# The second round of experts moved into the loop of paired experts

## The chip, the core and the metric

One NeuronCore of a Trainium2 chip runs the whole program. The metric is the device time of one execution in microseconds (us); the kernel before took 1325.14 us, the median of 3 runs (1324.2 to 1325.58). The engines are TensorE (PE; PEld is its weight load), VectorE (DVE), ScalarE (ACT), GpSimd (POOL) and SyncE (SP), which issues nearly all DMAs here.

## The reference, cut to what matters

Two blocks of a model of width 1024 on 256 tokens. The change touches the last part, a mixture of 64 experts of which each token uses two; all 64 experts' weights (6 MiB each, float32) are read in any case.

```python
def hier_moe(x, w_group, b_group, w_expert, b_expert, w_gate, w_up, w_down):
    """Top-1 expert group, then top-2 experts within it; SwiGLU experts. x: (B,T,D)."""
    ...
    def run_block(args):
        xb, e = args
        h = jax.nn.silu(xb @ w_gate[e]) * (xb @ w_up[e])
        return h @ w_down[e]
```

The kernel computes, for each expert, up to 32 tokens (SLOTS) that are picked by a one-hot product, and adds the weighted result to the residual in PSUM. w_gate and w_up are 1024 x 512 for each expert, w_down is 512 x 1024.

## The kernel before, in words

The program is written engine by engine, with semaphores by hand. Up to about 426 us it runs the two blocks' attention parts, with projection weights streaming through a ring of six slots of 2 MiB in SBUF (`ring`, 128 partitions x 4096 float32 a slot). From then on it runs 16 rounds of 4 experts (GROUP = 4, ROUNDS = 16). In each round TensorE picks the tokens, computes gate and up of an expert (`gate_and_up`), and its down product (`down`), and at the end of the round adds all four to the output sum (`sum_round`).

Rounds come in three kinds. Rounds 0 and 1 are unrolled, an expert at a time (`expert_round(n, fixed=n)`). Rounds 2 to 14 run in a loop over pairs of experts (`paired_round`): experts e and e+1 lie in the two halves of the partitions, gate and up of a pair (`pair_gate_up`, 256 TensorE products in the trace) fill `hidden_pair_in`, and one down product (`down_of_pair`, 32 in the trace) serves both. Round 15 is unrolled again (`last_round`).

Memory for weights in flight: the six ring slots; `spare` (two slots) and `extra`/`qk` (two slots, right behind `spare`); `early_down` (one slot) and the four quarters of `late_down`. In the loop of pairs these are `first_set` (ring slots 0 to 3: the gate of a pair in 0 and 1, its up in 2 and 3), `second_set` (spare and qk) and `down_pair` (ring slots 4 and 5). `first_set` serves the pairs with q = 0, `second_set` those with q = 1.

SyncE alone sets the order of the loads: its program is a list of waits and DMAs, and a wait holds back all that is behind it. `hidden_taken(n)` waits until n experts' gate and up products are done, `down_taken(n)` until n experts' down products are done, `first_part_used` counts chunks of expert 0's gate and up, so that their slots are filled again piece by piece. `load_pair(e, q, frees)` issues gate, up and the two down loads of a pair, each behind its wait; `load_further_pairs` is SyncE's loop of them. `load_first_experts` (L750) fills all memory with experts 0 to 3 as the attention parts release it. Expert 3's down weights come in quarters (`load_late_down`).

`hidden_zeros` is a part of `early_down` that VectorE has to clear (L2185) before the first paired round, and that experts 2 and 6 used for their down weights before.

Of the kernel before, what the change touches and what calls it, by code (L numbers as in the profile page):

```python
# [199 lines left out]
def build(nc, t):  # L200

    where, const_cols = const_layout()
    with ExitStack() as ctx:
# [250 lines left out]
        second_gate_up_landed = [sem(f"second_gate_up_landed{i}") for i in range(GROUP)]  # L454
        second_down_landed = [sem(f"second_down_landed{i}") for i in range(GROUP)]
# [156 lines left out]
        def _(sp):  # L612
# [70 lines left out]

            def load_pair(e, q, frees):

                for name, k, free in (("w_gate_2", 0, frees[0]), ("w_up_2", 1, frees[1])):
                    free()
                    src = t[name][0, bass.ds(e, 2)].rearrange("e (p c) f -> (e p) (c f)", c=2 * KD)
                    sp.dma_start(weight_sets[q][:, k, :], src).then_inc(gate_up_landed[q], 16)
                frees[2]()  # L690
                for parity in range(2):
                    src = t["w_down_2"][0, bass.ds(e + parity, 1)].rearrange("e (f k) n -> f (e k n)", k=2 * 4)
                    sp.dma_start(down_pair[parity::2, :], src).then_inc(down_landed[parity], 16)  # L693
# [56 lines left out]
            def load_first_experts():  # L750
# [12 lines left out]
                gate_or_up("w_gate_2", 1, extra[:, 0, :], first_gate_up_landed[1])  # L763
                sp.wait_ge(gla_gated, 2)
                sp.wait_ge(out_in_psum, OUT0["g"] + TILES)
                gate_or_up("w_gate_2", 3, spare[:, 0, :], first_gate_up_landed[3])
# [6 lines left out]
                gate_or_up("w_up_2", 2, ring[:, 4, :], first_gate_up_landed[2])  # L773
# [4 lines left out]
            for part in range(4):  # L778
# [28 lines left out]
            def fifth_used():  # L807

                hidden_taken(6)()
                down_taken(6)()  # L810

            load_pair(8, 0, (hidden_taken(5), fifth_used, down_taken(8)))
# [535 lines left out]
        def _(dve):  # L1348
# [837 lines left out]
            with dve.Fori(2, ROUNDS - 1) as r:  # L2186
                paired_round(r)
# [49 lines left out]
        def _(pe):  # L2237
# [625 lines left out]
            def gate_up_of(n, i):  # L2863
# [3 lines left out]
                if n == 1 and i >= 2:  # L2867
                    return (extra, spare)[i - 2]
# [196 lines left out]
```

## Time and profile before

| | us |
|---|---|
| median of 3 runs | 1325.14 |
| lowest, highest | 1324.2, 1325.58 |
| the profiled execution | 1324.78 |
| its span, first to last instruction | 1322.9 |
| TensorE busy in it | 1054.4 |
| VectorE, ScalarE busy | 440.9, 271.5 |
| bytes moved by DMA | 463.93 MB |

The profile page gives busy times and slices of one execution; queries to its trace give windows (mean bandwidth and the clock granted to TensorE in a stretch), and the instructions of an engine in order of time with what they waited for. Idle time of an engine counts only where that engine sets the end.

### The profile page before, as it was taken

Reading aid. Unit: us, or ns where it says so; the run is one execution under the profiler, and the core shown is the slowest. Engines: PE = TensorE matmul, PEld = TensorE weight load, DVE = VectorE, ACT = ScalarE, POOL = GpSimd, SP = SyncE. Lnnn points to the kernel's source line nnn. Section 1 sums busy time; section 2 is a strip of 40 time slices with the busy share of each in tenths; the row PEclk is TensorE's granted clock in tenths of the full one; section 3 lists DMA queues with packets and bytes.
Section 4 is the critical chain, followed back from the end, with each engine's and each line's share of the span. In section 5 each row is a group of like instructions: output and inputs, shape, how many; then the busy total and the mean of one; then the engine's idle time right before and its main releaser. Section 6 shows DMA issues by size and latency. Waiting matters only on the chain.

```text
span 1322.9 us, 28883 instructions
## 1 busy us (share of the span) xinstructions
PE 1054.4 (80%) x12988; PEld 685.3 (52%) x12988; DVE 440.9 (33%) x928; ACT 271.5 (21%) x574; POOL 41.9 (3%) x38
## 2 busy tenths in 40 slices
PE   9999999999999865777485768658686866868685
PEld 6998778888877433343242434334342423434242
DVE  4798776688876211010110101111010101101021
ACT  5655353747562100000000000000000000000001
POOL 0000201002120000000000000000000000000000
PEclk9999999999999988898898988889797979879798
DMA  8572455325397999999999999999999999999996
GB/s 319 170 251 74 160 191 191 100 99 198 120 381 308 415 433 429 408 431 432 436 430 432 436 432 431 433 435 429 434 435 431 431 435 433 430 433 435 426 419 282
DMA packets 52842, 463.93 MB, mean 351 GB/s; under 512 B 6268, under 2 KB 15286, under 8 KB 38071
## 3 DMA queue, kind: packets, MB, share of 16 engines
q1 hardware_dynamic: 52000, 460.81, 83.9%
q10 hardware_dynamic: 790, 2.40, 0.5%
q8 instruction: 37, 0.61, 0.2%
q14 instruction: 15, 0.11, 0.0%
HBM read 462.15 MB, written 1.05 MB: 350 GB/s over the span
## 4 chain that ended last, share of the span: by engine, by line
PE 47%; DMA 41%; DVE 6%; SPq 2%; issue 2%; ACT 1%; POOL 0%; POOLq 0%; DVEq 0%; ACTq 0%
DMA second_set<-in_w_up 37%; PE bank L2276 17%; PE bank L2943 9%; PE bank L2853 8%; PE bank L2247 3%; PE bank L2824 2%; DMA ring<-in_w_up 2%; DMA ring<-in_w_down 2%; PE bank L2841 1%; SPq L693 1%; DVE ring_lo L1407 1%; PE bank L2323 1%; PE bank L2432 1%; PE bank L2340 1%; PE bank L2457 1%
## 5 line engine op out<-in xcount | busy, mean ns | idle before, releaser
L2853 PE MATMUL bank<-ring,early_down 128*64 128x512 f32 x832 | 209.7, 662 | 53.4 <-DVE early_down L2088 46.7
L2276 PE MATMUL bank<-ring_lo,xt_hi 128*128 128x512 f32 (+3 forms) x608 | 192.4, 385 | 1.1 <-DVE mixed_lo L1425 1.0
L2853 PEld LDWEIGHTS bank<-ring,early_down 128*64 128x64 f32 x832 | 67.8, 152 | 181.7 <-issue 150.9
L2956 PE MATMUL bank<-consts 128*32 128x32 f32 x52 | 7.5, 229 | 153.3 <-DMA second_set<-in_w_up 123.8
L1290 ACT ACTIVATE expert_area<-bank 128x128 f32<-128x128 f32 x64 | 15.1, 275 | 555.2 <-PE bank L2943 481.8
L2276 PEld LDWEIGHTS bank<-ring_lo,xt_hi 128*128 128x128 f32 x608 | 110.6, 188 | 21.9 <-issue 1.5
L2943 PE MATMUL bank<-second_set,expert_area 64*32 64x256 f32 x3328 | 120.0, 454 | 1.4 <-issue 1.4
L2943 PE MATMUL bank<-ring,expert_area 64*32 64x256 f32 x3328 | 101.8, 401 | 3.5 <-issue 3.5
L2086 DVE TENSOR_TENSOR early_down<-expert_area,bank 128x128 f32<-128x128 f32 x52 | 17.4, 374 | 242.2 <-ACT expert_area L1290 242.2
L2943 PEld LDWEIGHTS bank<-second_set,expert_area 64*32 64x32 f32 x3328 | 70.4, 127 | 45.6 <-issue 28.0
L2106 DVE COPY consts<-bank 64x512 f32<-64x512 f32 x26 | 18.0, 694 | 218.5 <-PE bank L2853 218.5
L2956 PEld LDWEIGHTS bank<-consts 128*32 128x32 f32 x52 | 4.2, 125 | 166.5 <-DMA second_set<-in_w_up 135.2
L2276 PE MATMUL bank<-ring_lo,xt_lo 128*128 128x512 f32 (+2 forms) x224 | 85.0, 379 | 0.0
L2943 PEld LDWEIGHTS bank<-ring,expert_area 64*32 64x32 f32 x3328 | 70.2, 113 | 26.7 <-issue 8.2
L1300 ACT COPY consts<-bank 64x512 f32<-64x512 f32 x26 | 15.0, 578 | 257.2 <-PE bank L2853 257.2
L2917 PE MATMUL bank<-consts,expert_area 128*128 128x512 f32 x120 | 55.1, 601 | 14.9 <-DVE consts L2106 12.8
L2929 PEld LDWEIGHTS bank<-consts,wide 128*64 128x64 f32 x1664 | 51.0, 138 | 9.9 <-issue 9.9
L1407 DVE TENSOR_TENSOR ring_lo<-ring,ring_lo 128x2048 fp32r<-128x2048 f32 (+3 forms) x30 | 50.6, 1709 | 10.4 <-ACT ring_lo L972 10.1
L2929 PE MATMUL bank<-consts,wide 128*64 128x64 f32 x1664 | 52.8, 224 | 0.0
L2077 DVE COPY expert_area<-bank 128x256 f32<-128x256 f32 x16 | 6.8, 424 | 134.3 <-PE bank L2816 134.3
L896 POOL TENSOR_TENSOR rstd<-var,power 128x1 f32<-128x1 f32 (+3 forms) x15 | 17.3, 1156 | 1061.8 <-DVE var L2210 898.7
L2917 PEld LDWEIGHTS bank<-consts,expert_area 128*128 128x128 f32 x120 | 21.6, 189 | 48.5 <-issue 48.5
(363 smaller groups left out, 1401.4 us busy)
## 6 DMA issues: line engine op xcount, KB each, us to landing
ring<-in_w_down SPq DMA_DIRECT2D x60, 2048.0 KB, 17.0
ring<-in_w_gate SPq DMA_DIRECT2D x13, 4096.0 KB, 27.0
ring<-in_w_up SPq DMA_DIRECT2D x13, 4096.0 KB, 36.2
second_set<-in_w_gate SPq DMA_DIRECT2D x13, 4096.0 KB, 29.0
second_set<-in_w_up SPq DMA_DIRECT2D x13, 4096.0 KB, 38.2
ring<-in_w_gate SPq DMA_DIRECT2D x6, 2048.0 KB, 13.4
ring<-in_w_up SPq DMA_DIRECT2D x6, 2048.0 KB, 14.6
ring<-in_moba_w_kv SPq DMA_DIRECT2D x4, 2048.0 KB, 8.4
```

The lines of the kernel that those rows point to most:

```text
L896: nc.gpsimd.tensor_tensor(rstd[:, a:a + w], var[:, a:a + w], power[:, 0:w], ALU.pow).then_inc(rsqrt_done, 1)
L1290: nc.scalar.activation(act_g_pair[of], hidden_pair_in[of][:, 0:P], ACT.Silu).then_inc(silu_done, 1)
L1407: last = nc.vector.tensor_tensor(lo, w, hi.bitcast(F32), ALU.subtract)
L2086: nc.vector.tensor_tensor(own[:, of, :, :, of], *gate_up, ALU.mult).then_inc(hidden_ready, 1)
L2106: nc.vector.tensor_copy(expert_out[64 * q:64 * q + 64, 512:1024], pair_down_in[64:128, :]).then_inc(down_drained_dve, 2)
L2247: last = nc.tensor.transpose(tr_bank[n % 2][0:cols, P * i:P * i + rows], x, ident[0:rows, 0:rows])
L2276: last = nc.tensor.matmul(dst, x, w[:, c, :], start=(piece == 0 and c == 0 and n == 0), stop=(piece == 1 and c == per - 1 and n == 2))
L2824: last = nc.tensor.matmul(hidden_in[SLOTS * j:SLOTS * j + SLOTS, :], picked[:, c, SLOTS * i:SLOTS * i + SLOTS], both[:, :, c, j, :], start ...
L2853: last = nc.tensor.matmul(pair_down_in[64 * half:64 * half + 64, :], turned, down_pair[:, at:at + 512], start=(k == 0), stop=(k == 7))
L2917: nc.tensor.matmul(final_sum[tile][half][:], back[:, P * tile:P * tile + P], expert_out[:, 512 * half:512 * half + 512], start=False, stop ...
L2929: last = nc.tensor.matmul(bank[c // 8][64 * parity:64 * parity + 64, 64 * (c % 8):64 * (c % 8) + 64], rows[:, tile, c % 8, :, c // 8], slo ...
L2943: last = nc.tensor.matmul(hidden_pair_in[parity][SLOTS * j:SLOTS * j + SLOTS, :], picked_pairs[rows, c, SLOTS * q:SLOTS * q + SLOTS], both ...
```

## The change

Round 1 is no longer unrolled: the loops of TensorE, ScalarE and VectorE over paired rounds begin at 1 instead of 2, and SyncE loads experts 4 to 7 as two pairs. For that, round 0 uses other slots: gate and up of expert 0 stay in ring slots 0 and 1, those of expert 1 move to slots 2 and 3, their down weights lie in slots 4 and 5, expert 2 uses `spare` and `early_down`, expert 3 `extra` and `late_down`. The loads of the first experts keep their places in SyncE's list except for the names. The eight pieces that refill slots 0 and 1 while expert 0 is computed now hold the gate weights of experts 4 and 5. Counts of semaphores shift accordingly.

```diff
                 gate_or_up("w_gate_2", 0, ring[:, 0, :], first_gate_up_landed[0])
                 projected("w_in_2", 4)
-                down(0, ring[:, 2, :], first_down_landed[0])
+                gate_or_up("w_gate_2", 1, ring[:, 2, :], first_gate_up_landed[1])
...
-                gate_or_up("w_up_2", 3, spare[:, 1, :], first_gate_up_landed[3])
+                gate_or_up("w_up_2", 2, spare[:, 1, :], first_gate_up_landed[2])
...
-                gate_or_up("w_up_2", 1, extra[:, 1, :], first_gate_up_landed[1])
+                gate_or_up("w_up_2", 3, extra[:, 1, :], first_gate_up_landed[3])
...
                 down(1, ring[:, 5, :], first_down_landed[1])
-                gate_or_up("w_gate_2", 2, ring[:, 3, :], first_gate_up_landed[2])
+                gate_or_up("w_up_2", 1, ring[:, 3, :], first_gate_up_landed[1])
                 load_late_down(0)
                 projected("w_out_2", 1)
                 gate_or_up("w_up_2", 0, ring[:, 1, :], first_gate_up_landed[0])
-                gate_or_up("w_up_2", 2, ring[:, 4, :], first_gate_up_landed[2])
+                down(0, ring[:, 4, :], first_down_landed[0])
...
-                at = slice(1024 * part, 1024 * part + 1024)
-                for k, name in enumerate(("w_gate_2", "w_up_2")):
-                    sp.dma_start(ring[:, k, at], t[name][0, 4].rearrange("(p c) f -> p (c f)", c=KD)[:, at]).then_inc(
-                        second_gate_up_landed[0], 16)
+                for k in range(2):
+                    at = slice(SLOT * k + 1024 * part, SLOT * k + 1024 * part + 1024)
+                    sp.dma_start(first_set[:, 0, at], pair_of("w_gate_2", GROUP)[:, at]).then_inc(gate_up_landed[0], 16)
                 if part == 2:
                     load_late_down(2)
-            down_taken(1)()
-            down(5, ring[:, 2, :], second_down_landed[1])
             hidden_taken(2)()
-            for k, name in enumerate(("w_gate_2", "w_up_2")):
-                gate_or_up(name, 6, extra[:, k, :], second_gate_up_landed[2])
+            sp.dma_start(first_set[:, 1, :], pair_of("w_up_2", GROUP)).then_inc(gate_up_landed[0], 16)
             down_taken(2)()
-            down(4, ring[:, 5, :], second_down_landed[0])
-            hidden_taken(3)()
-            for k, name in enumerate(("w_gate_2", "w_up_2")):
-                gate_or_up(name, 5, ring[:, 3 + k, :], second_gate_up_landed[1])
-            down_taken(3)()
-            down(6, early_down[:], second_down_landed[2])
-            hidden_taken(4)()
-            for k, name in enumerate(("w_gate_2", "w_up_2")):
-                gate_or_up(name, 7, spare[:, k, :], second_gate_up_landed[3])
-            down_taken(5)()
-            down(7, ring[:, 5, :], second_down_landed[3])
...
-            load_pair(8, 0, (hidden_taken(5), fifth_used, down_taken(8)))
-            load_pair(10, 1, (hidden_taken(8), hidden_taken(7), down_taken(10)))
-            load_further_pairs(3 * GROUP, ROUNDS - 4)
+            load_down_pair(GROUP)
+            load_pair(GROUP + 2, 1, (hidden_taken(3), hidden_taken(4), down_taken(6)))
+            load_further_pairs(2 * GROUP, ROUNDS - 3)
...
             expert_round(0, 0, taken=True)
-            expert_round(1, 1)
             nc.vector.memset(hidden_zeros, 0.0)
-            with dve.Fori(2, ROUNDS - 1) as r:
+            with dve.Fori(1, ROUNDS - 1) as r:
                 paired_round(r)
...
-            for n in range(2):
-                expert_round(n, fixed=n)
+            expert_round(0, fixed=0)
             pe.wait_ge(routing_ready, 1)
             most = pe.value_load(largest[0:1, 0:1], min_val=0, max_val=SEQ)
-            with pe.Fori(2, ROUNDS - 1) as r:
+            with pe.Fori(1, ROUNDS - 1) as r:
                 paired_round(r)
```

`load_down_pair(e)` and `pair_of(name, e)` are the two statements that `load_pair` already had, under names of their own.

## Rows read from the trace of the kernel before

**Rows 1.** The page: GB/s in 40 slices of 33 us; the chain that ended last.

```profile
GB/s 319 170 251 74 160 191 191 100 99 198 120 381 308 415 433 429 408 431 432 436 430 432 436 432 431 433 435 429 434 435 431 431 435 433 430 433 435 426 419 282
...
PE 47%; DMA 41%; DVE 6%; SPq 2%; issue 2%; ACT 1%; POOL 0%; POOLq 0%; DVEq 0%; ACTq 0%
DMA second_set<-in_w_up 37%; PE bank L2276 17%; PE bank L2943 9%; PE bank L2853 8%; PE bank L2247 3%; PE bank L2824 2%; DMA ring<-in_w_up 2%; DMA ring<-in_w_down 2%; PE bank L2841 1%; SPq L693 1%; DVE ring_lo L1407 1%; PE bank L2323 1%; PE bank L2432 1%; PE bank L2340 1%; PE bank L2457 1%
```

**Rows 2.** Windows: from:to, length, then busy us of each engine; last GB/s.

```profile
core 0: us, PE busy (x) PEld busy (x) DVE busy (x) ACT busy (x) POOL busy (x), PEclk, DMA share, GB/s
400.00:480.00 80.00, 66.11 (x731) 43.84 (x733) 28.07 (x91) 14.98 (x29) 1.08 (x2) 0.96 0.96 390
480.00:537.50 57.50, 39.43 (x660) 21.40 (x654) 8.94 (x23) 3.55 (x11) 0.00 (x0) 0.88 1.01 432
537.50:545.00 7.50, 2.85 (x40) 1.11 (x44) 0.69 (x1) 0.58 (x1) 0.00 (x0) 0.73 0.92 341
```

**Rows 3.** SyncE's timeline: start us, duration us, line, what is issued.

```profile
414.65 0.80 SPq L670 DMA_DIRECT2D ring<-in_w_up  x2
...
436.65 0.33 SPq L670 DMA_DIRECT2D qk<-in_w_gate  x1
...
449.73 0.33 SPq L670 DMA_DIRECT2D spare<-in_w_gate  x1
...
538.77 1.12 SPq L693 DMA_DIRECT2D ring<-in_w_down  x2
```

**Rows 4.** TensorE's timeline, round 0 (start us, us, line, tiles, [idle before]).

```profile
431.20 1.93 PE L2841 MATMUL bank<-ring,consts 128*32 128x256 f32 x32 [1.15 <-DVE consts L2096]
...
446.04 3.64 PE L2824 MATMUL bank<-spare,expert_area 128*32 128x256 f32 x64
...
453.84 3.67 PE L2917 MATMUL bank<-consts,expert_area 128*128 128x512 f32 x8 [1.08 <-DVE consts L2101]
457.35 3.73 PE L2806 MATMUL bank<-consts,wide 128*128 128x128 f32 x32
```

**Rows 5.** TensorE's timeline, first paired products (round 2).

```profile
513.31 0.44 PE L2956 MATMUL bank<-consts 128*32 128x32 f32 x2 [7.80 <-DMA ring<-in_w_up]
513.68 5.34 PE L2943 MATMUL bank<-ring,expert_area 64*32 64x256 f32 x127
520.02 3.69 PE L2943 MATMUL bank<-ring,expert_area 64*32 64x256 f32 x128 [1.00 <-issue]
526.21 0.37 PE L2943 MATMUL bank<-ring,expert_area 64*32 64x256 f32 x1 [2.51 <-issue]
...
529.15 9.56 PE L2853 MATMUL bank<-ring,early_down 128*64 128x512 f32 x32 [2.20 <-DVE early_down L2088]
```

**Rows 6.** TensorE's timeline, the next paired round (round 3).

```profile
568.13 4.06 PE L2929 MATMUL bank<-consts,wide 128*64 128x64 f32 x128
...
573.51 7.14 PE L2943 MATMUL bank<-ring,expert_area 64*32 64x256 f32 x256
...
583.22 7.09 PE L2853 MATMUL bank<-ring,early_down 128*64 128x512 f32 x32 [2.20 <-DMA ring<-in_w_down]
```

**Rows 7.** DMA queues that moved anything in 560 to 1270 us: packets, MB.

```profile
q1 hardware_dynamic: 11215, 306.70, 100.3%
q10 hardware_dynamic: 2, 0.00, 0.0%
```

**Rows 8.** Windows: TensorE's granted clock (PEclk, third from the end).

```profile
527.00:530.00 3.00, 0.85 (x2) 0.32 (x4) 1.70 (x4) 0.00 (x0) 0.00 (x0) 0.56 0.99 426
...
571.00:583.00 12.00, 8.87 (x300) 6.51 (x296) 2.81 (x8) 0.45 (x2) 0.00 (x0) 1.00 1.01 437
```

**Rows 9.** Loads issued in 400 to 440 us: median us from issue to landing.

```profile
ring<-in_w_up SPq DMA_DIRECT2D x2, 2048.0 KB, 10.5
```

**Rows 10.** VectorE's timeline: first picked tokens of round 1, and the clearing.

```profile
459.34 0.69 DVE L2071 TENSOR_TENSOR expert_area<-bank,pick_gain 128x512 f32<-128x512 f32 x1 [5.11 <-PE bank L2806]
...
497.87 0.48 DVE L2185 MEMSET early_down<- 128x512 f32 x1 [0.17 <-issue]
```

More of the change, by code:

```diff
@@ L453, in build @@
         first_part_used = sem("first_part_used")
-        second_gate_up_landed = [sem(f"second_gate_up_landed{i}") for i in range(GROUP)]
-        second_down_landed = [sem(f"second_down_landed{i}") for i in range(GROUP)]
         gate_up_landed = [sem(f"gate_up_landed{i}") for i in range(2)]
@@ L682, in load_expert, with pair_of, load_down_pair @@
                 down(e, ring[:, 4 + parity, :], down_landed[parity])
+            def pair_of(name, e):
+                return t[name][0, bass.ds(e, 2)].rearrange("e (p c) f -> (e p) (c f)", c=2 * KD)
+            def load_down_pair(e):
+                for parity in range(2):
+                    src = t["w_down_2"][0, bass.ds(e + parity, 1)].rearrange("e (f k) n -> f (e k n)", k=2 * 4)
+                    sp.dma_start(down_pair[parity::2, :], src).then_inc(down_landed[parity], 16)
             def load_pair(e, q, frees):
@@ L687, in load_pair @@
                     free()
-                    src = t[name][0, bass.ds(e, 2)].rearrange("e (p c) f -> (e p) (c f)", c=2 * KD)
-                    sp.dma_start(weight_sets[q][:, k, :], src).then_inc(gate_up_landed[q], 16)
+                    sp.dma_start(weight_sets[q][:, k, :], pair_of(name, e)).then_inc(gate_up_landed[q], 16)
                 frees[2]()
-                for parity in range(2):
-                    src = t["w_down_2"][0, bass.ds(e + parity, 1)].rearrange("e (f k) n -> f (e k n)", k=2 * 4)
-                    sp.dma_start(down_pair[parity::2, :], src).then_inc(down_landed[parity], 16)
+                load_down_pair(e)
             def projected(name, b):
@@ L1307, in expert_rounds @@
                         drain_down(base + r, i)
-            expert_rounds(2, 0)
-            with act.Fori(2, ROUNDS - 1) as r:
+            expert_rounds(1, 0)
+            with act.Fori(1, ROUNDS - 1) as r:
                 for q in range(2):
@@ L2865, in gate_up_of @@
                 if n == 0:
-                    return (ring[:, 0:2, :], extra, ring[:, 3:5, :], spare)[i]
-                if n == 1 and i >= 2:
-                    return (extra, spare)[i - 2]
-                if n == 1:
-                    return ring[:, 3 * (i % 2):3 * (i % 2) + 2, :]
+                    return (ring[:, 0:2, :], ring[:, 2:4, :], spare, extra)[i]
                 return ring[:, 2 * (i % 2):2 * (i % 2) + 2, :]
@@ L2875, in down_of @@
                 if n == 0:
-                    return (ring[:, 2, :], ring[:, 5, :], early_down, late_down)[i]
-                if n == 1:
-                    return (ring[:, 5, :], ring[:, 2, :], early_down, ring[:, 5, :])[i]
+                    return (ring[:, 4, :], ring[:, 5, :], early_down, late_down)[i]
                 return ring[:, 4 + i % 2, :]
+            pieces_of_first = 16 * (8 + 1)
+            paired_loads = (pieces_of_first + 32 * (ROUNDS - 3), 32 * (ROUNDS - 2))
             def expert(n, i, fixed=None, unsignalled=0):
@@ L2887, in expert @@
                     pe.wait_ge(first_gate_up_landed[i], 32)
[L2888 to L2889 removed]
                 else:
[L2891 removed]
+                    pe.wait_ge(gate_up_landed[i % 2], 64 * (n - (ROUNDS - 1)) + (paired_loads[i % 2] + 32 * (i // 2) + 32
                                                                            - 32 * unsignalled * (i % 2)))
@@ L2902, in expert @@
                     pe.wait_ge(first_down_landed[i], 64 if i == 3 else 16)
-                elif fixed == 1:
-                    pe.wait_ge(second_down_landed[i], 16)
                 else:
-                    pe.wait_ge(down_landed[i % 2], 32 * (n - 2) + (16 * (i // 2) + 16 - 16 * unsignalled * (i % 2)))
+                    pe.wait_ge(down_landed[i % 2], 32 * (n - 1) + (16 * (i // 2) + 16 - 16 * unsignalled * (i % 2)))
                 if i:
@@ L2952, in paired_round @@
                 for q in range(2):
-                    pe.wait_ge(gate_up_landed[q], 32 * (n - 2) + 32)
+                    pe.wait_ge(gate_up_landed[q], 32 * (n - 1) + (32, pieces_of_first)[q == 0])
                     if q == 0:
@@ L2962, in paired_round @@
                     for landed in down_landed:
-                        pe.wait_ge(landed, 32 * (n - 2) + (16 * q + 16))
+                        pe.wait_ge(landed, 32 * (n - 1) + (16 * q + 16))
                     down_drained(GROUP * n + 2 * q)
```

10 lines of the change are left out of this document (2 added, 8 removed).

## The prediction

> **What bounds the kernel now.** I read the page's slices first [rows 1]: each of the 40 slices is 33 us, and from the fifteenth (463 us) to the last but one the core's DMA engines move 408 to 436 GB/s, after 381, 308 and 415; the chain that ended last is DMA for 41% and PE for 47%, of which the biggest DMA entry is the wait for the paired experts' weights. So from about 400 us the time is bytes over bandwidth, and TensorE waits for weights in every later round. Nothing that TensorE, VectorE or ScalarE does there is worth anything, unless it leaves the DMA engines without queued work. The question about this change is therefore: does the queue run dry at other places than before, and for how long?
>
> Next the windows [rows 2]. Between 400 and 480 us the engines moved 390 GB/s x 80 us = 31.2 MB, then 432 GB/s. Between 537.5 and 545 they moved only 341 GB/s: against 432 that is 91 x 7.5 / 432 = 1.6 us lost. The queue was empty there. The bookkeeping says why: from 400 us until then SyncE had issued 27 portions of 2 MiB (56.6 MB, counted from the code); 31.2 MB were moved by 480, 57.5 us x 432 GB/s = 24.8 MB by 537.5, and the last 0.6 MB take until 538.8 us. The next load was issued at 538.77 [rows 3], when the slow first paired down product had ended (529.15 + 9.56 = 538.71 [rows 5]). A load issued at the moment the queue empties costs 1.6 us: that is the start-up of the flow. So the shortage of such a gap is (issue time - moment the queue is empty + 1.6 us), if positive. No later slice before the last rounds shows such a dip [rows 1].
>
> **The change part by part.**
>
> Before round 0 nothing changes in the queue: the same number of 2 MiB loads hang on the same waits in the same order; only names and slots are exchanged. One moved load matters: expert 0's down weights now stand in second place behind its up weights, both issued from 414.65 us [rows 3], and are needed at 431.2 us [rows 4] (before, second place held a load that only expert 2 used). The two loads that stood there took 10.5 us to land as their median, a mean of two [rows 9]. If the first had needed only 2.1 MB / 0.432 = 4.9 us, the second took 16.1 us and landed at 430.8 (at equal times it landed at 425.2). So it is there in time: cost 0, covered by expert 0's own gate and up products; a later landing would be paid one for one through the step costed below. The eight small pieces stay eight, of the same 512 KB, on the same waits, but hold gate weights of two experts.
>
> From there the order differs. Before, round 1's twelve loads of 2 MiB were released one by one, the last of them only by expert 4's down product. After: the pair's up load at the wait that row 436.65 ends, its two down loads and the next pair's gate at the two expert products that follow, and that pair's up at 449.73 [rows 3]. All are released earlier than they can be moved, so the queue stays full; but the next portion, the down weights of experts 6 and 7, waits for the end of experts 4 and 5's down product (down_taken(6)), and behind that wait on SyncE stand the gate and up loads of experts 8 and 9, though their slots are free earlier. Issued from 400 us until then: 15 x 2.097 = 31.46 MB. 31.2 are moved at 480.0, so the queue is empty at 480.6 us. This is the number to beat: the first paired down product has to end by about 479.
>
> When does it end? TensorE's round 0 is untouched: its sum of the round ends at 453.84 + 3.67 = 457.5 and the pick products begin at 457.35 [rows 4]. Paired picks take 4.06 us [rows 6], to 461.4, and in that row's round gate and up begin 1.3 us later (573.51 - 568.13 - 4.06), an upper bound since a load may end that gap: here at 462.7. Their weights are there: 18.9 MB lie ahead of and in the up load, which leave the queue at about 451.5 us (the 12.3 MB from there to 31.2 take 28.5 us), 11 us ahead; landing may lag behind that by all of these before it costs anything. Warm and unhindered, gate and up take 7.14 us, then 2.5 us pass to the down product, which takes 7.09 [rows 6]: 479.6.
>
> But **the first pass through the loop's code is not unhindered**. In the kernel before TensorE ran 127 products of the first paired gate and up, stood 1.0 us, ran 128, stood 2.5 us, and ran the last one; these stops say "issue", no semaphore ends them [rows 5]. No later pass has them, and in 560 to 1270 us no instruction packet is moved at all [rows 7]: the loop stays loaded. So the stops are the fetching of code, in blocks of 128 product-and-load pairs, 256 instructions. From entering a block to executing the next took 520.02 - 513.31 = 6.7 us and 526.21 - 520.02 = 6.2 us, with the DMA engines full of weights. The last of the unrolled single experts takes 453.84 - 446.04 = 7.8 us for 96 pairs [rows 4], slower than blocks arrive; paired picks and gate and up run 128 pairs in 4.06 and 3.6 us, faster than they arrive.
>
> The trace shows stops of 1.0 and 2.5 us at block borders. The Trainium skill, "Runtime: NRT & Kernel Launch" (Instruction fetch mechanics), says instead that the sequencer fetches the next block of 256 instructions while it works on one, and that a border's cost is mostly hidden. By that rule the down product ends at 479.6 and the sum is -1.0 us (the rival "not slower"); by the rows it is what follows. The size of the block agrees with the distance between the stops, the hiding doesn't.
>
> Before, TensorE stood 7.8 us waiting for weights ahead of these products, and the queue held out until 538.8, so of the stops and the slow clock only 1.6 us remained. After, it arrives with its weights landed, and the stops are on the path. Their place: the removed round is 426 pairs and 9 waits, 861 instructions = 3 x 256 + 93, so block borders move 46 pairs later in the loop: to pick 48 and to gate-and-up 45 and 173 (an estimate, from the borders at 127 and 255). With 6.4 us a block: pick 48 is entered at 457.35 + 48 x 0.0317 = 458.9; product 45 would be reached at 464.0 but its block is there at 465.3; 128 products x 27.9 ns later, at 468.9, it stands until 471.7; the remaining 82 end at 474.0. Plus 2.5 us: the down product begins at 476.6.
>
> Its duration has two ends: 7.09 us at 2.4 GHz [rows 6], 9.56 us in the first paired round [rows 5], where the granted clock had fallen to 0.56 in 527 to 530 us, 1.2 GHz for most of it, after stops much like these; in a round without stops it stayed 1.00 [rows 8]. I take 9.56: the nearest row is the first pass. It ends at 486.1 (at 7.09: 483.7).
>
> The shortage is 486.1 - 480.6 + 1.6 = 7.1 us (warm 4.7). The old gap of 1.6 us at 538.8 goes: 12.6 MB are issued at about 486 and flow from 487.7 for 29 us, to 517; pair 6 ends well before: with its up load landed by about 486, gate and up of 7.1 us, one stop of 2.5, the 2.5 us between and a down product of up to 9.6 us give some 508. The memset of the zeros, 0.48 us, moves ahead of the first paired round; VectorE idles 5.11 us ahead of its first picked tokens there [rows 10], so it costs 0 (0.5 us without that cover). ScalarE's loops only shift their bounds: 0. That TensorE does round 1 in fewer products saves nothing, since the queue sets the pace.
>
> Sum: -1.6 + 7.1 = +5.5 us. The profiled execution took 1324.78 us (span 1322.9), 0.36 below the median of 1325.14; on the median: **1330.7 us**.
>
> **The rivals.**
>
> Warm: as forecast, but the clock stays up: -1.6 + 4.7 = +3.1, 1328.3 us. For it: the stops (1.3 and 2.8 us) alternate with full-speed work. Against: in the kernel before similar stops sufficed.
>
> Not slower: the code is there in time, because TensorE comes with blocks in hand. Then the down product ends at 479.6, the shortage is 0.6 us, and -1.6 + 0.6 = -1.0 gives 1324.1 us. It decides at an end before 479: any block that takes over some 4 us from entry to use makes a stop. For it: no stop in round 0. Against: 6.2 and 6.7 us.
>
> Both gaps: pair 6 is late too and the queue runs dry a second time at 517: +5.5 + 1.6 = 1332.3 us. It needs pair 6 to be 7 us later than reckoned.
>
> The change doesn't do what it says to the queue: the queue empties at some other point and for the 1.6 us that it did before, and the time stays 1325.1 us. For it speaks that bytes and pace are the same; against it, that the emptying at 480.6 follows from counted bytes.
>
> **How the numbers follow.** Forecast 0.45, warm 0.24, not slower 0.15, both gaps 0.05, no difference 0.07, and 0.04 for a gain over 0.2% of which no row tells (with no gap at all the sum is -1.6, still within). The estimate of the borders is part of the forecast's width: with others the down product would end 3 us earlier to 2 us later. A measurement of this kernel can tell about 0.2%, 2.65 us, from no change: the forecast, both gaps and 0.14 of the warm case count as slower, 0.64; the rest of it, not slower and no difference stay within, 0.32; 0.04 is faster. The range goes from 1324.0, the not-slower case, to 1333.0, a second gap or a slow tail of gate and up.
>
> **What would show it.** Right: windows with a dip of the GB/s near 480 to 488 us worth some 7 us and none at 540; SyncE's first issue of two down loads for experts 6 and 7 at about 486; stops named "issue" of over 1 us at about products 45 and 173 of the first paired gate and up; clock below 1 after 472. Wrong: a down product that ends before 480, stops that are missing, or a queue that was emptied before 480.6 because pair loads move faster than 432 GB/s.

## The result and the profile after

The changed kernel takes 1329.7 us, the median of 7 runs (1328.21 to 1330.44), against 1325.14 us before: the ratio is 1.0033 (95% interval 1.0023 to 1.0043), so it is 0.33% slower, about 4.4 us. A second set of 7 runs of the same kernel on another occasion gave 1329.67 us, ratio 1.0034 (1.0023 to 1.0045). The profiled execution took 1328.21 us (span 1326.4), that of the second set 1329.69 (span 1327.8); the kernel before, 1324.78 (span 1322.9).

The page of the changed kernel, with the lines that [rows 1] shows of the kernel before: the GB/s of 40 equal slices of 33 us, and the chain that ended last.

```profile
GB/s 324 165 250 75 158 190 190 100 102 202 119 373 322 426 339 432 430 437 432 432 434 431 433 434 431 435 432 432 436 429 433 435 431 434 433 430 435 428 427 281
...
PE 48%; DMA 40%; DVE 6%; issue 2%; SPq 2%; ACT 1%; POOL 0%; DVEq 0%; POOLq 0%; ACTq 0%
```

The fifteenth slice (464 to 497 us) fell from 433 to 339 GB/s, and the seventeenth rose from 408 to 430: one hole in the flow of weights was opened, a smaller one closed. After it the slices have 427 to 437 GB/s, before the change 419 to 436. Windows of the changed kernel, to be read against [rows 2] (from:to, length, then busy us of each engine, granted clock, DMA share, GB/s):

```profile
400.00:480.00 80.00, 66.91 (x939) 44.92 (x939) 28.24 (x91) 13.27 (x27) 1.08 (x2) 0.98 0.96 393
480.00:490.00 10.00, 10.00 (x194) 5.44 (x198) 0.69 (x1) 0.58 (x1) 0.00 (x0) 0.96 0.41 136
490.00:537.50 47.50, 36.27 (x564) 18.32 (x542) 6.07 (x14) 1.47 (x5) 0.00 (x0) 0.89 1.00 433
537.50:545.00 7.50, 0.00 (x0) 0.00 (x0) 0.69 (x1) 0.58 (x1) 0.00 (x0) 0.82 1.02 441
```

In 480 to 490 us the DMA engines moved 136 GB/s while TensorE was busy for all 10 us. The hole cost (1 - 136 / 433) x 10 = 6.9 us; in the second profile the same window shows 80 GB/s:

```profile
480.00:490.00 10.00, 10.00 (x148) 4.89 (x152) 0.69 (x1) 0.58 (x1) 0.00 (x0) 0.87 0.26 80
```

That is 8.2 us. The old hole (341 GB/s in 537.5 to 545) is gone. What ended the hole is on SyncE's timeline (start us, us, line, what is issued), beside [rows 3]:

```profile
449.69 0.33 SPq L696 DMA_DIRECT2D second_set<-in_w_up  x1
485.44 1.12 SPq L690 DMA_DIRECT2D ring<-in_w_down  x2
486.94 0.35 SPq L696 DMA_DIRECT2D ring<-in_w_gate  x1
487.39 0.46 SPq L696 DMA_DIRECT2D ring<-in_w_up  x1
509.25 1.22 SPq L690 DMA_DIRECT2D ring<-in_w_down  x2
```

Nothing is issued between 449.69 and 485.44 us, and then twelve megabytes at once. And TensorE's timeline (start, us, line, operands, idle time before it and what ended that) shows what SyncE waited for; [rows 5] has the same work in the kernel before:

```profile
457.41 4.06 PE L2905 MATMUL bank<-consts,wide 128*64 128x64 f32 x128
...
462.44 1.52 PE L2919 MATMUL bank<-ring,expert_area 64*32 64x256 f32 x46
465.07 3.69 PE L2919 MATMUL bank<-ring,expert_area 64*32 64x256 f32 x128 [1.11 <-issue]
471.28 2.77 PE L2919 MATMUL bank<-ring,expert_area 64*32 64x256 f32 x82 [2.52 <-issue]
473.98 0.44 PE L2799 MATMUL bank<-consts,expert_area 128*128 128x128 f32 x2
476.62 8.78 PE L2836 MATMUL bank<-ring,early_down 128*64 128x512 f32 x32 [2.20 <-DVE early_down L2072]
485.33 0.25 PE L2932 MATMUL bank<-consts 128*32 128x32 f32 x2
```

Two stops that no semaphore ends, of 1.11 and 2.52 us, stand after 46 and after 174 of the 256 gate and up products, and the down product is slow at 8.78 us (7.09 in a later round [rows 6]). SyncE's load follows its end by 0.04 us.

The records of the DMAs give, for each kernel, the time at which a certain number of bytes had been moved. The lead or lag between two kernels read this way is used below; for the changed kernel, in us behind the kernel before:

| MB moved (time before, us) | first profile | second profile |
|---|---|---|
| 100 (467) | -0.3 | -0.4 |
| 130 (537), behind the new hole | +6.4 | +7.6 |
| 145 (574), behind the old one | +4.2 | +5.5 |
| 430 (1233), the last round | +4.0 | +5.3 |
| 460 (1303) | +3.5 | +4.8 |

The loss is made in one place, about a third of it comes back at once, and from there to 1230 us nothing changes.

### The profile page after: what moved, and what is told of

Its sections match the earlier page's. It is cut to its first block, busy times and chain, and to the rows that moved or that the text cites. A ratio compares the mean times of both kernels' runs of the same rounds, so it can differ in the third digit from the quotient of the medians.

```text
span 1326.4 us, 29499 instructions
## 1 busy us (share of the span) xinstructions
PE 1038.7 (78%) x13280; PEld 683.6 (52%) x13280; DVE 438.6 (33%) x920; ACT 268.1 (20%) x567; POOL 41.9 (3%) x38
## 4 chain that ended last, share of the span: by engine, by line
PE 48%; DMA 40%; DVE 6%; issue 2%; SPq 2%; ACT 1%; POOL 0%; DVEq 0%; POOLq 0%; ACTq 0%
DMA second_set<-in_w_up 37%; PE bank L2259 17%; PE bank L2919 9%; PE bank L2836 8%; DMA ring<-in_w_down 3%; PE bank L2230 3%; PE bank L2807 2%; SPq L690 1%; DVE ring_lo L1391 1%; PE bank L2824 1%; PE bank L2306 1%; PE bank L2415 1%; PE bank L2323 1%; PE bank L2440 1%; DVE early_down L2072 1%
## 5 line engine op out<-in xcount | busy, mean ns | idle before, releaser
L2836 PEld LDWEIGHTS bank<-ring,early_down 128*64 128x64 f32 x896 | 70.5, 143 | 188.2 <-issue 157.1
L2919 PE MATMUL bank<-ring,expert_area 64*32 64x256 f32 x3584 | 105.8, 391 | 3.6 <-issue 3.6
L2919 PEld LDWEIGHTS bank<-second_set,expert_area 64*32 64x32 f32 x3584 | 73.9, 123 | 42.1 <-issue 21.4
L2919 PEld LDWEIGHTS bank<-ring,expert_area 64*32 64x32 f32 x3584 | 73.8, 110 | 29.5 <-issue 8.3
L2905 PEld LDWEIGHTS bank<-consts,wide 128*64 128x64 f32 x1792 | 54.9, 138 | 10.6 <-issue 10.6
L2905 PE MATMUL bank<-consts,wide 128*64 128x64 f32 x1792 | 56.8, 224 | 0.0
L2109 DVE TENSOR_TENSOR expert_area<-bank,pair_gain 128x512 f32<-128x512 f32 x28 | 19.4, 692 | 92.5 <-PE bank L2905 92.5
```

Of the source, the lines that this page charges most:

```text
L2109: nc.vector.tensor_tensor(picked_pairs[:, 8 * half:8 * half + 8, :], bank[half][:].rearrange("p (c s) -> p c s", c=8), gains.to_broadcast( ...
L2836: last = nc.tensor.matmul(pair_down_in[64 * half:64 * half + 64, :], turned, down_pair[:, at:at + 512], start=(k == 0), stop=(k == 7))
L2905: last = nc.tensor.matmul(bank[c // 8][64 * parity:64 * parity + 64, 64 * (c % 8):64 * (c % 8) + 64], rows[:, tile, c % 8, :, c // 8], slo ...
L2919: last = nc.tensor.matmul(hidden_pair_in[parity][SLOTS * j:SLOTS * j + SLOTS, :], picked_pairs[rows, c, SLOTS * q:SLOTS * q + SLOTS], both ...
```

## The experiments

The theory: time is bytes at some 433 GB/s, plus the time for which the DMA queue is empty. The change makes it empty at 480 us, because SyncE's next loads hang on the first paired down product, and the code fetches and the low clock make that product end late. To tell apart were: whether the hole is the loss at all, whether it is the order of SyncE's waits or TensorE's lateness, whether the stops are code, what makes them long, and whether the wait between gate and up and the down product lowers the clock. The kernel before, run beside them, was at 1324.83 to 1324.98 us each time.

| kernel | median us | ratio to before (95%) |
|---|---|---|
| changed, again | 1329.67 | 1.0034 (1.0023 to 1.0045) |
| gate weights ahead of the wait (e1) | 1324.87 | 1.0000 (0.9991 to 1.0009) |
| code moved by 47 pairs (e2) | 1330.23 | 1.0039 (1.0025 to 1.0053) |
| wait filled with products (e3) | 1326.58 | 1.0015 (1.0004 to 1.0027) |
| the same, second set | 1327.79 | 1.0020 (1.0011 to 1.0030) |
| TensorE 4 us late (e4) | 1333.14 | 1.0062 (1.0048 to 1.0076) |
| kernel before with e1's order, other exit (e5) | 1331.59 | 1.0050 (1.0037 to 1.0063) |
| empty queue during the first pass (e6) | 1331.41 | 1.0043 (1.0029 to 1.0058) |
| e1 with e5's exit (e7) | 1330.18 | 1.0038 (1.0026 to 1.0050) |
| e1 with a third exit (e8) | 1328.69 | 1.0036 (1.0023 to 1.0049) |

### Every step from the wait on, 4 us later

```diff
             expert_round(0, fixed=0)
+            fill(9)          # 9 products of 128 x 256 whose result is overwritten
             pe.wait_ge(routing_ready, 1)
```

> The changed kernel with nine more products on TensorE between round 0 and the loop (about 4.1 us, into a bank that is idle then, once): everything in the first paired round comes 4 us later, nothing else changes. Theory A: the gap in the loads grows by the same 4 us (the next loads are issued at about 489.5 instead of 485.4) and so does the time: 1333.8 us, ratio 1.0065. Rival B (the end doesn't hang on that gap): less than 1 us more.

Measured: 1333.14 us, against an expected 1333.8. The filler took 4.05 us on TensorE's timeline (18 products in the trace):

```profile
457.49 4.05 PE L2928 MATMUL bank<-consts 128*128 128x256 f32 x18
```

SyncE's next issue is as much later, 489.48 us instead of 485.44:

```profile
489.48 1.12 SPq L690 DMA_DIRECT2D ring<-in_w_down  x2
```

From the hole to 1230 us the bytes are 3.9 to 4.2 us behind the changed kernel's first profile. So the end of the first paired down product sets the time one for one, and there is no slack in front of it. That this end moved by the filler's own 4 us is partly chance. The filler also moves the code, so that the stops came after 28 and 156 products, and what followed the second one differs from the changed kernel:

```profile
475.27 4.51 PE L2919 MATMUL bank<-ring,expert_area 64*32 64x256 f32 x100 [3.34 <-issue]
482.35 7.09 PE L2836 MATMUL bank<-ring,early_down 128*64 128x512 f32 x32 [2.20 <-DVE early_down L2072]
```

The down product began 5.7 us later, but took 7.09 us instead of 8.78, and so it ended 4.0 us later.

### The hole closed by the order of the loads alone

```diff
-                        used = hidden_taken(...)
-                        load_pair(e, q, (used, used, down_taken(e)))
+                        hidden_taken(...)()
+                        sp.dma_start(weight_sets[q][:, 0, :], pair_of("w_gate_2", e))...
+                        down_taken(...)()
+                        load_down_pair(...)      # of pair e - 2
+                        sp.dma_start(weight_sets[q][:, 1, :], pair_of("w_up_2", e))...
```

The down weights of the last looped pair are then loaded behind the loop.

> The changed kernel with another order on SyncE: the gate load of the next pair goes ahead of the wait for the last pair's down product, then the two down loads, then the up load (gate, down, up instead of down, gate, up, in the whole loop). Same loads, same memory, same products. Theory A (the changed kernel loses its time because the queue is empty from about 480 to 487 us, until the first paired down product ends): the gate load of experts 8 and 9 is issued at about 474 and keeps the engines busy for 9.7 us, to about 490, so neither a gap near 480 nor one near 540 is left; 6.9 us less than the changed kernel, some 1322.8 us, 0.9983 of the kernel before, faster than both. Rival B (what is lost is lost to the paired form of round 1's loads, or is given back by later waits): the gap closes and the time stays at about 1329.7, ratio 1.003. Rival C (the new order makes down loads late in every round): above 1331.

Measured: 1324.87 us, 4.8 less than the changed kernel and the same as the kernel before, but 2 us more than expected. Its SyncE rows in the stretch:

```profile
474.88 0.35 SPq L725 DMA_DIRECT2D ring<-in_w_gate  x1
486.23 1.51 SPq L690 DMA_DIRECT2D ring<-in_w_down  x2
487.84 0.53 SPq L728 DMA_DIRECT2D ring<-in_w_up  x1
```

And its windows:

```profile
480.00:490.00 10.00, 10.00 (x172) 5.14 (x177) 0.69 (x1) 0.58 (x1) 0.00 (x0) 0.96 1.00 431
537.50:545.00 7.50, 6.85 (x152) 3.81 (x156) 0.69 (x1) 0.58 (x1) 0.00 (x0) 1.00 1.00 433
1235.00:1240.00 5.00, 2.49 (x39) 1.00 (x43) 0.69 (x1) 0.58 (x1) 0.00 (x0) 1.00 0.74 256
```

TensorE was no faster here: stops of 0.17 and 2.52 us, 82 products behind them in 4.46 us, a down product of 8.78 us that ended at 486.05:

```profile
470.24 4.46 PE L2926 MATMUL bank<-ring,expert_area 64*32 64x256 f32 x82 [2.52 <-issue]
477.27 8.78 PE L2843 MATMUL bank<-ring,early_down 128*64 128x512 f32 x32 [2.20 <-DVE early_down L2079]
```

Yet the hole is gone, since one load of 4 MB stands ahead of the wait. The bytes run 6.9 to 7.2 us ahead of the changed kernel from 500 to 1230 us, and from 550 us on some 3.0 us ahead of the kernel before. So the loss of the change is the queue's, through SyncE's order; TensorE's lateness counts only because loads whose slots were free (gate and up of experts 8 and 9) stood behind a wait for something else. The two missing microseconds are a new hole at 1235 to 1240 us: (1 - 256 / 432) x 5 = 2.0 us. Of the lead over the kernel before 1.6 us are left behind it. The medians show none of that: e1's is 1.5 us above its profiled execution (1323.37 us), that of the kernel before 0.4.

### The stops: code, and why they are long

The first kernel moves the code: the warming products ahead of the loop are cut into four times as many, which adds 47 pairs of instructions in front and changes none of the loop's work.

```diff
-                for _ in range(n):
-                    nc.tensor.matmul(score_bank[0][:], warm_in[:, 0:P], warm_in[:, P:P + 512], ...)
+                for k in range(4 * n + (2 if n == 9 else 0)):    # 128 columns each
+                    nc.tensor.matmul(score_bank[0][:, ...], warm_in[:, 0:P], warm_in[:, ...], ...)
```

> The changed kernel with 47 more product-and-load pairs at the very start of TensorE's code (the products that keep it busy there are cut into four each, same time), so that the borders of the code blocks in the loop lie where they lay in the kernel before: at pick 1, and at about products 127 and 255 of gate and up. Theory A with the block model (some 6.4 us from entering a block to the next one's first product): the weights' products begin at 463.9 instead of 462.4, stops of about 2.8 us before products 127 and 255, the down product ends 2.5 to 3 us later, at about 488, and the time is 2.5 to 3 us more: 1332.5 us, ratio 1.0055. Rival D (the stops follow the loop's entry or the weights, not the place in the code): stops remain at 46 and 174, the time stays 1329.7.

Measured: 1330.23 us. The code borders lie 47 products earlier: the stop at 174 is now at 127, the next one, which lay behind the 256 products, at 255, and the one at 46 has left them:

```profile
462.74 3.68 PE L2920 MATMUL bank<-ring,expert_area 64*32 64x256 f32 x127
468.13 3.69 PE L2920 MATMUL bank<-ring,expert_area 64*32 64x256 f32 x128 [1.71 <-issue]
474.05 0.40 PE L2920 MATMUL bank<-ring,expert_area 64*32 64x256 f32 x1 [2.24 <-issue]
...
477.06 9.26 PE L2837 MATMUL bank<-ring,early_down 128*64 128x512 f32 x32 [2.20 <-DVE early_down L2072]
```

That the stops belong to places in the code, 256 instructions apart, is thereby shown. The size of the effect was missed: the down product ended at 486.32, 0.9 us later and not 2.5 to 3, and the time is 0.5 us more. A whole block was reached in 5.4 us (468.13 - 462.74) and 5.9 us (474.05 - 468.13) here, against 6.2 us in the changed kernel (471.28 - 465.07).

The second kernel empties the queue around the same code, by holding back the loads of experts 6 and 7:

```diff
-            load_pair(GROUP + 2, 1, (hidden_taken(3), hidden_taken(4), down_taken(6)))
+            load_pair(GROUP + 2, 1, (hidden_taken(6), hidden_taken(6), down_taken(6)))
```

> The changed kernel, but the gate and up loads of experts 6 and 7 wait until the first paired gate and up products are done, so that the queue is empty from about 461 to 472 us while TensorE fetches the loop's code. Theory A with the code model (a stop is a fetch of code that queues behind the weights in the DMA engines): the second stop, at product 174, vanishes or falls below 0.5 us, the one at 46 shrinks; the gate and up products end some 2.5 us earlier. The time grows all the same, since the queue is empty for longer: about 11 us of gap instead of 6.9, near 1333.5. Rival G (the stops come from entering the loop, not from the full queue): both stops stay, 1.1 and 2.5 us.

Its windows around the first paired gate and up and the down product:

```profile
460.00:463.00 3.00, 2.21 (x78) 1.84 (x80) 1.22 (x4) 0.00 (x0) 0.00 (x0) 1.00 0.25 104
463.00:469.00 6.00, 6.00 (x230) 4.92 (x222) 0.00 (x0) 0.00 (x0) 0.00 (x0) 1.00 0.02 5
474.00:477.00 3.00, 3.00 (x10) 1.21 (x8) 0.00 (x0) 0.00 (x0) 0.00 (x0) 0.50 1.19 513
```

TensorE's timeline in them:

```profile
462.28 7.69 PE L2919 MATMUL bank<-ring,expert_area 64*32 64x256 f32 x256
469.90 0.44 PE L2799 MATMUL bank<-consts,expert_area 128*128 128x128 f32 x2
472.54 8.78 PE L2836 MATMUL bank<-ring,early_down 128*64 128x512 f32 x32 [2.20 <-DVE early_down L2072]
```

With 5 GB/s on the DMA engines the same 256 products ran without a stop, in 7.69 us (7.14 in a later round [rows 6]). The code is at the same place and was fetched for the first time here too: the instruction queue's packets start at 461.19, 464.61 and 468.31 us, 3.4 and 3.7 us apart, where in the changed kernel they start at 462.67 and 468.79, 6.1 us apart. In both a packet takes 1.0 to 1.2 us once it moves. So what makes the stops is the full DMA queue: behind the weights a block of code arrives every 6 us and without them in under 4, while TensorE runs through one in 3.6. As 3.4 and 3.7 us are about TensorE's own pace here, the run gives only an upper bound for the fetch without weights. The Trainium skill, "Runtime: NRT & Kernel Launch" (Instruction fetch mechanics), has the cost of a border mostly hidden. That agrees with the empty queue of this run and not with the full one of the changed kernel, where the two borders cost 1.11 and 2.52 us.

The time, 1331.41 us, is 2 us less than expected but above the changed kernel's, as it must be for a kernel whose queue stands empty for longer. Against the changed kernel the bytes are 10.9 us behind at 100 MB, and 3.5 to 3.6 us behind after the next loads, which went out 4.1 us earlier than there (481.36).

### The low clock of the down product

In the run above the granted clock fell to 0.50 in 474 to 477 us, that is to the lower of its two levels, 1.2 GHz, with no stop before: the down product took its 8.78 us all the same. TensorE had stood 2.2 us for VectorE ahead of it. So I filled that wait, in each paired round for its first pair, with four products whose result is overwritten:

```diff
+                        fill(4)          # behind the turning of the weights, if q == 0
```

> The changed kernel with four more products into a bank that is idle then, between gate and up of a first pair (q = 0) and its down product, where TensorE waits 2.2 us for the hidden values: the clock should not fall. Their results are overwritten by the down product. Theory A: the first paired down product takes 7.1 instead of 8.8 us and ends 1.7 us earlier, at about 483.7; the time falls by 1.7 us to 1328.0, ratio 1.002. Rival E (the clock falls all the same, since the stops of the code come before): the down product stays at 8.8 us or more, time 1329.7.

Measured: 1326.58 us, 3.1 less than the changed kernel; the intervals of the two ratios overlap (1.0004 to 1.0027 and 1.0023 to 1.0045). The profiled execution took 1328.54 us, though, almost as long as the changed kernel's, so the median's gain cannot be read from it. It shows this:

```profile
470.99 4.29 PE L2919 MATMUL bank<-ring,expert_area 64*32 64x256 f32 x82 [3.34 <-issue]
475.21 0.56 PE L2799 MATMUL bank<-consts,expert_area 128*128 128x128 f32 x2
475.61 1.89 PE L2928 MATMUL bank<-consts 128*128 128x256 f32 x8
477.98 7.09 PE L2836 MATMUL bank<-ring,early_down 128*64 128x512 f32 x32 [0.48 <-DVE early_down L2072]
```

The down product went at full speed, as expected, but the 82 products after the second stop took 4.29 us instead of 2.77, and the down product ended at 485.07, only 0.3 us ahead of the changed kernel. A second set of runs has another profile:

> The same kernel as e3_filled_wait, for a second profile: in the first one the tail of 82 gate-up products was slow (4.29 us) and the down product fast (7.09 us), so that the down product ended only 0.3 us earlier than in the changed kernel, while the median time was 3 us less. If the median time comes of the wait, a usual execution has SyncE's issue of pair 6's down weights 1.5 to 3 us ahead of the changed kernel's 485.44 to 486.74 us, and the time is again 1326 to 1327.5 us. If not, the issue lies within 0.5 us of it and the time at 1329 to 1330 us.

Measured: 1327.79 us over 10 runs, between the two expectations (1326 to 1327.5 and 1329 to 1330), and the profiled execution again well above the median, 1329.8 us: stops of 1.74 and 2.51 us, 82 products in 4.46 us, down product 7.09 us, issue at 486.39. An execution near the median was not profiled. The tail differs between executions of the unfilled kernel too: 2.77 us in the first profile and 4.07 in the second:

```profile
470.95 4.07 PE L2919 MATMUL bank<-ring,expert_area 64*32 64x256 f32 x82 [2.79 <-issue]
```

The first paired round of two profiles alone would show little: e4, with the same wait of 2.20 us unfilled, has 7.09 us too. The later rounds show more, as each has the same wait ahead of its first down product. In e3's two profiles, with the wait filled, all 28 first down products took 7.09 us. In the changed kernel's two, 10 of 28 took 8.60 to 8.79 us and 18 took 7.09, all after 2.20 to 2.29 us of waiting. So the wait is not enough to bring the clock down, but with it filled the product behind it was never slow. The low clock was not gone from the round: in e3, 18 of the 28 second down products, after an unfilled wait of 1.91 us, took 8.78 us, and in the changed kernel 2 of 28. The medians of e3's two sets lie 3.1 and 1.9 us below the changed kernel's; how filling the wait makes that, where the profiles show some 0.3 us of it at the hole, stays open.

### The same order in the kernel before, and at the exit

If the hole is all, the kernel before, whose own hole is at 538.8 us [rows 2, 3], must gain by the same order. To avoid e1's hole at 1236 us, in this kernel and in e7 the gate and up loads of expert 60 were put ahead of the down weights of experts 58 and 59 at the loop's exit:

```diff
+            hidden_taken(e - 2)()
+            for k, name in enumerate(("w_gate_2", "w_up_2")):        # expert 60
+                gate_or_up(name, e, ring[:, k, :], gate_up_landed[0])
             down_taken(e - 2)()
             load_down_pair(e - 2)                                    # experts 58, 59
```

> The kernel before (round 1 unrolled), with the loads of the paired loop in the order gate, down, up from pair 10 on and expert 60's loads ahead at the exit. Theory A: its gap of 1.6 us at 538.8 closes and nothing else moves: 1323.5 us, ratio 0.9988. If then the changed kernel in the same order (e7) has the same time within 0.6 us, the paired form of round 1 is worth nothing by itself, and the whole difference between before and after is the gap. Rival B (round 1 in pairs is faster or slower by itself): e5 and e7 differ by 2 us or more.

> As e1_gate_first, and at the loop's exit the gate and up loads of expert 60 also go ahead of the wait for the last pair but one (there the queue was empty for some 2 us in e1: 256 GB/s in 1235 to 1240 us). Theory A: 1.9 us less than e1's 1324.87, so 1323.0 us, ratio 0.9985: the queue is never empty from about 427 us on. Rival F (the end hangs on the last experts' products, not on their loads): no change against e1, ratio 1.000.

Both missed, by 7 and 8 us: 1330.18 us for the changed kernel in this form (e7) and 1331.59 us for the kernel before (e5). Their difference of 1.4 us lies between what the first expectation gives for its two sides (0.6 or less, 2 or more). Up to 1230 us they did as expected. In e5 the hole at 538.8 us is filled (430 GB/s in 537.5 to 545) and its bytes are 1.8 to 2.1 us ahead of the kernel before from 574 to 1230 us, those of e7 2.5 to 2.9 us: with the hole closed in both, the two kernels are only some 0.7 us apart there. But both lost far more behind the loop. The window 1260 to 1270 us of e7; the kernel before moved 399 GB/s there:

```profile
1260.00:1270.00 10.00, 9.03 (x34) 3.06 (x31) 1.75 (x7) 0.58 (x1) 0.00 (x0) 0.87 0.27 87
```

The same window of e5:

```profile
1260.00:1270.00 10.00, 7.70 (x28) 2.77 (x30) 0.00 (x0) 0.00 (x0) 0.00 (x0) 0.70 0.22 92
```

The down product of experts 58 and 59, on which all slots of the last round hang, began at 1258.64 in e7, 9.0 us after e1's 1249.62: two loads of 2 MB ahead of its weights pushed these back (a median of 19.3 us from issue to landing, 10.1 in e1), and when the queue emptied at 1260 us nothing could be issued until that product had ended. The two products, e1's first:

```profile
1249.62 10.06 PE L2843 MATMUL bank<-ring,early_down 128*64 128x512 f32 x32 [3.18 <-issue]
...
1258.64 9.02 PE L2843 MATMUL bank<-ring,early_down 128*64 128x512 f32 x32 [10.90 <-issue]
```

From 1230 us to the end e7 lost 6 us to e1, and e5 10 us to the kernel before.

The last kernel writes the exit in a third way: one gate load ahead of the down weights of 58 and 59, and slots of their own for gate and up of experts 62 and 63, so that those are issued early.

> e1 (gate weights of expert e, then the wait and the down weights of e-2, then up weights of e, in every paired round from round 1) with the loop's exit written the same way: down weights of pair 58 go out behind only one gate load, and gate and up weights of the last two experts have buffers of their own, so that none of them waits for another expert's products. Theory (the time is the bytes at some 433 GB/s plus the time for which the queue is empty; e7 lost its 6 us because two whole loads stood ahead of pair 58's down weights): no stretch after 427 us with the queue empty except a start-up at 1236 us that is hidden by the gate load; e1's 1.9 us at 1235:1240 come back, 1322.9 us, ratio 0.9985. Rival: the exit's order can't be won because any load ahead of pair 58's down weights delays them by its own length and the empty stretch appears later, at 1260:1270, as in e7: 1325 us or more.

Measured: 1328.69 us; the rival's side of it (1325 or more), by half of the rival's mechanism: the load ahead does delay the down weights, but no empty stretch follows. The queue holds out, as the theory wanted (410 GB/s at 1235 to 1240, 411 at 1260 to 1270, last weights moved at about 1307 us), and the weights are moved some 1.3 us earlier than e1's. TensorE ends later, as its timeline shows:

```profile
1254.20 9.96 PE L2851 MATMUL bank<-ring,early_down 128*64 128x512 f32 x32 [7.45 <-issue]
...
1317.18 1.51 PE L3010 MATMUL bank<-consts,tmp 32*128 32x256 f32 x16 [0.75 <-DVE consts L2161]
```

Windows of the same kernel near the end:

```profile
1290.00:1300.00 10.00, 10.00 (x48) 3.48 (x50) 0.69 (x1) 0.00 (x0) 0.00 (x0) 0.54 1.02 433
1310.00:1315.00 5.00, 3.85 (x76) 2.08 (x72) 0.69 (x2) 0.28 (x1) 0.00 (x0) 1.00 0.00 0
```

The down product of 58 and 59 began 4.6 us later than in e1, and TensorE's last product ended 5.9 us later (1318.69 against 1312.79), with no wait for a load in between, all 10 us busy in 1290 to 1300 at a clock of 0.54 (0.67 in e1), and no weights moved from 1310 on. So behind the loop TensorE's work from that down product on, 60 to 65 us in the kernels profiled, is a second bound beside the bytes: one load ahead of those down weights had TensorE end 5.9 us later, two in e7 6.6 us, there with up to 1.64 us of waiting for weights in between. The theory of bytes and holes alone is wrong for the last 80 us. None of these kernels beats the kernel before.

## Why the prediction was right

Forecast were 1330.7 us (1325.14 + 5.5 is 1330.6), 5.5 us above the kernel before; measured are 1329.7, and some 4.5 us. The path is the one forecast: the queue runs empty at 480 us because SyncE's loads hang on a late first paired down product. Single steps were missed, and some of the agreement is luck. Step by step:

- **Expert 0's down weights are in time.** Right: issued at 414.98, they took 12.4 us to land, so until 427.4, and their product began at 431.16 us.
- **The queue is empty at 480.6 us.** Right: 393 GB/s to 480 us against the 390 taken over from [rows 2], and 0.3 to 0.4 us earlier at 100 MB, so about 480.2 us.
- **Place and length of the stops.** Right: after 46 and 174 products (forecast 45 and 173), 1.11 and 2.52 us (forecast 1.3 and 2.8); down product at 476.62 (476.6). e2 shows that the place is the code's, and e6 that the length is the full queue's. That the 82 products behind the stops ran at full speed, as forecast, is luck: of the seven profiles with stops at these places only the first one of the changed kernel has it (2.77 us), the other six have 4.07 to 4.46. The rival "not slower" (code there in time) is out for this queue; in e6 it is what happens.
- **A slow down product.** Right that it is slow, a little large in size: 8.78 us in both profiles, not 9.56. The granted clock was 0.57 in 477 to 480 us, that is 1.2 GHz for most of it, and 1.00 in 483 to 486. The rival "warm" is out. The forecast put the slow clock down to the stops; e6 has the same 8.78 us without any, so as its cause the stops are not needed. The trace of the kernel before could have told: 8 of its 12 later rounds have a first down product of 8.58 to 8.78 us without a stop, and [rows 6, 8] show one of the other four.
- **The hole costs 7.1 us.** 6.9 and 8.2 us in two profiles. The second has its 82 products after the stop at 4.07 us and a slow down product besides. There the down product ended at 486.7 us (forecast 486.1, first profile 485.4): the slow tail outweighs the 0.8 us by which 9.56 was too long.
- **The old hole gives back 1.6 us.** Too small, and with the exit, below, it made the sum too high: the bytes came back by 2.1 to 2.2 us between 537 and 574 us. The 1.6 us were read from a window that ended too early: in 545 to 560 us the kernel before moved 422 GB/s, some 0.3 us less than at 432.
- **Nothing later changes.** Almost: 0.5 us more came back behind 1233 us, where the kernel before has a shallow dip of its own (399 GB/s in 1260 to 1270 us, 426 in the changed kernel). The forecast had no term for the loop's exit.
- **Pair 6 is in time.** Right: next issue at 509.25 (forecast some 508), 433 GB/s throughout 490 to 537.5 us; the rival "both gaps" is out. The way there was another: no stop of 2.5 us in its gate and up (7.14 us), but 6.91 us of waiting ahead of its down product instead of 2.5. Its down weights had only been issued at 485.44 and took a median of 11.3 us to land; the forecast had no term for that.

With the measured terms: +6.9 - 2.2 - 0.5 = +4.2 in the first profile and +8.2 - 2.1 - 0.5 = +5.6 in the second; the bytes at 460 MB are behind by 3.5 and 4.8 us, the spans by 3.5 and 4.9. Of the 0.7 us between, 0.3 to 0.4 are what the queue ran ahead before the hole; the rest may be the windows' coarseness.

## What to carry to other kernels

Where weights stream at full bandwidth, write down for each wait in the issuing engine's list the moment at which the queue behind it is empty, and compare it with the end of the work it waits for; a load whose slot is free must not stand behind a wait for another. Loads are not free to move forward either: what goes out earlier delays what follows it, so the same bookkeeping has to be made for the last rounds, where here the compute behind the loop was a second bound. And the first pass through the loop's code had stops here that no later pass had, so the queue shouldn't depend on that pass.

## What the runs showed of the hardware that I had not expected

- Fetching code is slowed by weights in flight: packets of the instruction queue 6.1 us apart with the DMA engines at some 430 GB/s, 3.4 to 3.7 us apart at 5 GB/s, for the same code; stops of 1.11 and 2.52 us in the one case and none in the other. Where in that path the fetch waits, the trace doesn't show: a packet itself takes about 1 us in both.
- TensorE's clock fell to its lower level after short idle times without any stop for code: 0.50 in 474 to 477 us in e6, after 2.2 us of waiting for VectorE; the same wait is followed by full speed elsewhere (7.09 us in e4 and in 18 of 28 rounds of the changed kernel's two profiles). With it filled the first down product of a round ran at 7.09 us in all 28 rounds of e3's two profiles, and the second one was slow in most of them.
- Executions of one kernel differ in this: the 82 products behind the second stop took 2.77 us in one profile of the changed kernel and 4.07 in another, and the two spans differ by 1.4 us. The stops themselves, at the same places behind a full queue, were 0.17 to 1.74 us for the first and 2.51 to 3.34 us for the second.
